# Swapping the rows of k and q for the rotation with small transfers, and the convolution of three blocks ahead of the softmax

## The chip, the cores and the metric

The kernel runs on all 8 cores of one Trainium2 chip. Each core computes 128 of the 1,024 output tokens and nothing is exchanged between cores. The metric is the device time in microseconds of the slowest core; smaller is better. Each core has five engines that run their own instruction lists: TensorE (PE, with weight loads shown as PEld), VectorE (DVE), ScalarE (ACT), GpSimd (POOL) and SyncE (SP). SP issues all transfers of this kernel. Engines meet through semaphores.

## The reference, cut to what matters

One layer of a hybrid block: a state-space scan and a sliding-window attention read the same normalized input, then a gated FFN follows.

```
h    = rmsnorm(x);  z, xbc, dt, q, k, v = split(h @ W_in)
xbc  = silu(causal_dwconv(xbc, conv_w) + conv_b)        # 4 taps; x, B, C of the scan
y    = ssd_chunked(xs, softplus(dt + bias), -exp(a_log), B, C) + d_skip * xs
ssm  = rmsnorm(y * silu(z))
q, k = partial_rope(rmsnorm(q)), partial_rope(rmsnorm(k))
attn = softmax_with_sinks(q k^T / 8 over a window of 128) v
x    = x + concat(ssm, attn) @ W_out
x    = x + (silu(dwconv(gate)) * value) @ W_ffn_out     # gate, value = rmsnorm(x) @ W_ffn_in

# partial_rope, first 16 of 64 dims of a head (x1 = dims 0..7, x2 = dims 8..15):
rot  = [x1 * cos - x2 * sin,  x2 * cos + x1 * sin,  the other 48 dims unchanged]
```

## The kernel before, in words

**Layout.** Channels lie on partitions and tokens on the free axis. A tile of k or q has two heads of 64 dims on its 128 partitions, so the rotation needs rows 0 to 7 of a head beside rows 8 to 15, which are other partitions. All weights are streamed in 114 tiles of 128 x 1024 f32 (512 KB) through slots in SBUF; SP issues them in the order of use, and each waits until the tile that had its slot is used up. Slot 0 to 7 serve the first 32 tiles. The first tile of z (`UNIT["z", 0]`, tile 24) waits until block 2's weights are split (L367).

**Order of the work.** Everything is written out by hand, one list for each engine. First windows of k, v, C and q are projected (`windows`, L1157). Then a loop over ten blocks `b` follows: blocks 0 and 1 are B, blocks 2 to 9 are the eight x blocks. In each, TensorE computes a block's two halves of 512 tokens (`block_half`, 24 matmuls each, L1335) and between and after them does small work for older blocks. Half 1 of block b is followed by the transposes of block b-1 (`turn_block`, L1346), which need that block's SiLU. After the loop come z (`late_windows`), the output projections, and the FFN, whose weights SP starts to load once the last half of block 9 is done (L362).

**A block on the other engines.** VectorE reads both halves out of PSUM (`take_half`, L897). ScalarE then computes the convolution's first tap (`conv_begin`, L470), VectorE the other three (`convolve`, L902), ScalarE the SiLU (`silu_x`, L475, at the head of the next block's turn). VectorE also computes segments (L933) and mix weights (`mix_weights`, L941) of block b-3, with exponentials by ScalarE between them, and the products of these go to TensorE (`scan_out`, L1384).

**Attention** is spread over blocks 4 to 9 in three parts: in blocks 4, 6 and 8 TensorE computes scores, VectorE the maxima (`tops`), ScalarE the exponentials (`exps`, L453) and VectorE the probabilities (`probs`, L839 to L841). In blocks 5, 7 and 9 TensorE turns the probabilities (`turn_probs`, L1263), ScalarE copies them (`copy_probT`, L459) and TensorE multiplies them with v (`values`, L1278). Part 0 has one column of probabilities, parts 1 and 2 have eight. In blocks 4, 6 and 8 ScalarE's list has `exps` ahead of `conv_begin`, and VectorE's has `probs` and `mix_weights` ahead of `convolve`.

**The rotation before.** The partner rows come from a matmul with a 128 x 128 signed permutation (`pair`): for k at the end of block 1 (`k_pairs`, L1210), for q in the middle of block 3 (`q_pairs`, L1224, three matmuls, which wait for the decay sums because they write the same PSUM bank). `k_finish` and `q_finish` on VectorE multiply that by the sine and add the product to what GpSimd made with the cosine.

**Around it.** In block 1, `read_b` (L911) writes transposed B over the space of raw k; the step sizes (`decays_end`, from L860) follow it on VectorE and need exponentials of ScalarE (L568). They end in dA, which TensorE's `sum_decays` (L1309) of block 2 needs.

Of the kernel before, what the change touches and what calls it, by code (L numbers as in the profile page):

```python
# [15 lines left out]
F32 = mybir.dt.float32  # L16
# [7 lines left out]
P = 128  # L24
# [93 lines left out]
for _name, _w in (("ident", P), ("ones", P), ("upto", P), ("after", P), ("pair", P), ("half", 2), ("cap6", NE), ("cap7", NE), ("fold", SSM_H)):  # L118
    CST[_name] = slice(_n, _n + _w)
    _n += _w  # L120
# [55 lines left out]
def build():  # L176
# [49 lines left out]
                  ("rest", [P, 2, NKEY], F32), ("qraw", [P, 8 * NQ], F32), ("turned", [P, 2, NKEY], F32), ("qsq", [P, 8 * NQ], F32)],  # L226
# [3 lines left out]
    x_sb, aT, probT, turns, ksq, k_wide, cconv, rest, qraw, turned, qsq = (  # L230
        late[n] for n in ("x_sb", "aT", "probT", "turns", "ksq", "k_wide", "cconv", "rest", "qraw", "turned", "qsq"))
# [39 lines left out]
    ident, ones, upto, after, pair, half, fold = (cst[:, CST[n]] for n in ("ident", "ones", "upto", "after", "pair", "half", "fold"))  # L271
# [31 lines left out]
    pair_ps = [pu[:, 0, 0:8 * QPAD], pa[:, 2, :], pa[:, 3, :]]  # L303
# [13 lines left out]
    k_sq, k_perm, k_ss, k_ms_done, k_widened, k_rs_turned, k_cos, k_done = (  # L317
        sem(n) for n in ("k_sq", "k_perm", "k_ss", "k_ms_done", "k_widened", "k_rs_turned", "k_cos", "k_done"))
    q_sq, q_perm, q_ss, q_ms_done, q_rs_done, q_cos, q_done = (
        sem(n) for n in ("q_sq", "q_perm", "q_ss", "q_ms_done", "q_rs_done", "q_cos", "q_done"))  # L320
# [35 lines left out]
    with ctx, nc.Block() as block:  # L356

        @block.sync
        def _(sp):
# [14 lines left out]

            sp.dma_start(vec[:, 0:NK], vec_d[:, 0:NK]).then_inc(gain_in, 16)
# [15 lines left out]
            for u in range(EARLY_SLOTS, NU):  # L391
                if u == EARLY_SLOTS + 2:
                    x_chunk(3)
                unit(u)
# [7 lines left out]
        def _(act):  # L402
# [147 lines left out]
            for b in range(2 + NK):  # L550
# [26 lines left out]
                if b == 2:  # L577
                    act.wait_ge(rest_sums, 1)
                    nc.scalar.activation(t4[:, 0:PRE_T, :], pa[:, 2, 0:PRE_T * SSM_H].rearrange("p (t h) -> p t h", h=SSM_H), ACT.Exp).then_inc(r_exp, 1)
                if b in (4, 6, 8):  # L580
                    exps((b - 4) // 2)
                conv_begin(b)
# [58 lines left out]
        def _(pool):  # L641
# [38 lines left out]
            for b in range(2 + NK):  # L680
# [17 lines left out]
                if b == 0:  # L698
                    pool.wait_ge(k_ms_done, 1)
# [19 lines left out]
        def _(dve):  # L719
# [76 lines left out]
            def k_finish():  # L796

                dve.wait_ge(k_perm, 1)
                dve.wait_ge(k_cos, 1)
                c.link(nc.vector.tensor_tensor(turned[:, :, :], two(pu[:, 1, :], NKEY), over(k_wave[:, 0, :], 2), ALU.mult))  # L800
                c.link(nc.vector.tensor_tensor(kT[:, :, :], kT[:, :, :], turned[:, :, :], ALU.add))
# [3 lines left out]
            def q_finish(a):  # L805
                q, other = qT[:, part_cols(a)], flat(turned[:, :, :])[:, 0:8 * part_q[a]]
                if a:
                    dve.wait_ge(q_done, a)
                dve.wait_ge(q_perm, a + 1)
                dve.wait_ge(q_cos, a + 1)  # L810
                c.link(nc.vector.tensor_tensor(by_block(other, a), by_block(pair_ps[a], a), part_wave(a, 0), ALU.mult))
# [95 lines left out]
            def read_b(g):  # L907
                dve.wait_ge(turned_x, g + 1)
                dve.wait_ge(k_cos, 1)
                dve.wait_ge(c_conv, 1)  # L910
# [130 lines left out]
            for b in range(2 + NK):  # L1041
# [34 lines left out]
                if b in (4, 6, 8):  # L1076
                    probs((b - 4) // 2)
# [4 lines left out]
                if b < 1 + NK:  # L1082
                    convolve(b)
# [63 lines left out]
        def _(pe):  # L1147
# [60 lines left out]
            def k_pairs():  # L1208
                pe.wait_ge(v_done, 1)
                mm(pu[:, 1, :], pair, flat(kraw[:, :, :]), start=True, stop=True).then_inc(k_perm, 1)  # L1210

            def turn_k_rs():
                pe.wait_ge(k_widened, 1)
                for t in range(2):
# [5 lines left out]
            def q_pairs(a):  # L1220
# [453 lines left out]
```

## Time and profile before

| What | Value |
|---|---|
| Median of 3 runs | 384.26 us (383.66 to 398.88) |
| Profiled execution | 384.35 us |
| Its span on the slowest core | 381.9 us (cores 379.0 to 381.9) |
| TensorE busy | 359.8 us (94%) |
| VectorE, ScalarE, GpSimd busy | 255.3, 190.3, 46.7 us |
| HBM read | 65.38 MB |
| Granted TensorE clock, both dies | 1.000 and 0.996 of full speed |

The profiled execution is one run of the program, shown for its slowest core. A span goes from the first instruction to the last; the time of the execution is 2.45 us longer than it. The engines overlap, so busy times do not add up to the span. Idle time of an engine matters only where somebody waits for that engine afterwards. Start times below are microseconds from the start of the span.

### The profile page before, as it was taken

To read this page: it belongs to the slowest core of one execution; us is meant where nothing else is said; L and a number is where in the kernel's file an instruction comes from. 1 tells how busy PE (TensorE), PEld (TensorE's weight loads), DVE (VectorE), ACT (ScalarE), POOL (GpSimd) and SP (SyncE) were. 2 spreads that over 40 slices of the span, in tenths; PEclk is the share of its full clock that TensorE was granted. 3 is DMA by queue.
4 is the path that set the end of the run, shared out by engine and by line. 5 is a ranking of instruction groups with operands and counts; after the bars stand their busy time and mean duration, and the time that the engine had idled before them with its cause. 6 is when DMAs were issued, how large, how long until landed. Compare 5 with 4: busy or idle time off the path is not lost.

```text
span 381.9 us, 7075 instructions; the slowest of 8 cores (379.0 to 381.9 us)
## 1 busy us (share of the span) xinstructions
PE 359.8 (94%) x2294; PEld 309.6 (81%) x2294; DVE 255.3 (67%) x456; ACT 190.3 (50%) x325; POOL 46.7 (12%) x57
## 2 busy tenths in 40 slices
PE   0999979999999999998999999999999999999995
PEld 0897778878778887886888799999888788889983
DVE  1679893678865775558646773226658788778775
ACT  2165850243434446264527442526656676667652
POOL 1000004600022521202301211201200000000000
PEclk9999989999999999999999999999999999999999
DMA  6999974010110101100110399999898999999101
GB/s 161 283 325 329 336 257 166 0 57 0 55 57 0 57 0 57 56 3 6 50 56 0 120 295 327 336 320 331 268 305 284 302 305 335 322 333 333 69 0 56
DMA packets 18323, 66.36 MB, mean 174 GB/s; under 512 B 2160, under 2 KB 2544, under 8 KB 17904
## 3 DMA queue, kind: packets, MB, share of 16 engines
q1 hardware_dynamic: 18288, 65.91, 53.5%
q8 instruction: 19, 0.31, 0.3%
q14 instruction: 16, 0.13, 0.1%
HBM read 65.38 MB, written 0.52 MB: 173 GB/s over the span
## 4 chain that ended last, share of the span: by engine, by line
PE 60%; DVE 13%; ACT 10%; issue 8%; DMA 7%; DVEq 0%; SPq 0%; ACTq 0%; POOLq 0%
PE ps_proj L1335 19%; PE ps_proj L1157 19%; PE ps_proj L1442 7%; DMA x_sb<-x 5%; PE ps_attn L1468 5%; DVE conv L902 4%; ACT w_hi L408 3%; PE ps_turn L1360 2%; DMA raw<-w 2%; DVE w_lo L725 2%; PE ps_turn L1346 2%; ACT prob L453 2%; PE ps_proj L1255 1%; PE ps_proj L1278 1%; DVE hT L748 1%
## 5 line engine op out<-in xcount | busy, mean ns | idle before, releaser
L1335 PE MATMUL ps_proj<-hT,w_hi 128*128 128x512 f32 x320 | 79.9, 402 | 0.0
L725 DVE TENSOR_TENSOR w_lo<-raw,w_hi 128x1024 fp32r<-128x1024 f32 x54 | 65.9, 1220 | 7.6 <-ACT w_hi L408 4.8
L1335 PEld LDWEIGHTS ps_proj<-hT,w_hi 128*128 128x128 f32 x320 | 58.8, 188 | 14.1 <-issue 1.1
L408 ACT ACTIVATE w_hi<-raw 128x1024 fp32r<-128x1024 f32 x54 | 56.5, 1045 | 2.6 <-DMA raw<-w 2.4
L1157 PE MATMUL ps_proj<-x_sb,raw 128*128 128x136 f32 (+2 forms) x224 | 37.7, 332 | 12.8 <-DMA raw<-w 9.9
L1157 PEld LDWEIGHTS ps_proj<-x_sb,raw 128*128 128x128 f32 x224 | 34.3, 207 | 16.8 <-issue 14.5
L902 DVE SCALAR_TENSOR_TENSOR conv<-pre,vec_sb,conv 128x1024 f32<-128x1024 f32 x30 | 43.7, 1455 | 4.6 <-ACT conv L470 2.1
L1157 PEld LDWEIGHTS ps_proj<-h,raw 128*128 128x128 f32 x352 | 42.6, 190 | 1.9 <-issue 0.2
L1157 PE MATMUL ps_proj<-h,raw 128*128 128x130 f32 x352 | 43.1, 275 | 0.0
L1335 PE MATMUL ps_proj<-hT,w_lo 128*128 128x512 f32 x160 | 40.7, 396 | 0.0
L1335 PEld LDWEIGHTS ps_proj<-hT,w_lo 128*128 128x128 f32 x160 | 30.1, 188 | 7.3
L1468 PE MATMUL ps_attn<-w_hi,hid 128*128 128x512 f32 x88 | 28.4, 405 | 1.7 <-DVE w_lo L725 1.7
L897 DVE TENSOR_TENSOR pre<-ps_proj,rs_x 128x512 f32<-128x512 f32 x20 | 13.6, 686 | 22.3 <-PE ps_proj L1335 21.9
L1442 PE MATMUL ps_proj<-w_hi,h2s 128*128 128x512 f32 (+1 forms) x96 | 25.5, 390 | 0.5 <-ACT w_hi L408 0.5
L470 ACT ACTIVATE conv<-pre,vec_sb 128x1024 f32<-128x1024 f32 x10 | 12.4, 1242 | 22.2 <-DVE pre L897 16.7
L982 DVE SCALAR_TENSOR_TENSOR cv<-gate,vec_sb,cv 128x128 f32<-128x128 f32 x44 | 15.5, 352 | 11.6 <-ACT cv L499 8.7
L475 ACT ACT_TABLE_LOAD x9 | 11.5, 1283 | 22.4 <-DVE conv L902 22.4
L1468 PEld LDWEIGHTS ps_attn<-w_hi,hid 128*128 128x128 f32 x88 | 15.7, 188 | 5.8 <-issue 2.9
L499 ACT ACTIVATE cv<-gate,vec_sb 128x128 f32<-128x128 f32 x22 | 10.8, 491 | 18.3 <-DVE gate L976 18.3
L1442 PEld LDWEIGHTS ps_proj<-w_hi,h2s 128*128 128x128 f32 x96 | 15.9, 188 | 2.9 <-issue 0.6
L665 POOL TENSOR_TENSOR Ce<-Ce,CT 128x260 f32<-128x260 f32 x8 | 8.0, 1003 | 67.8 <-ACT Ce L484 67.8
L1157 PE MATMUL ps_proj<-zy,raw 128*128 128x130 f32 x128 | 15.2, 276 | 0.0
(232 smaller groups left out, 542.1 us busy)
## 6 DMA issues: line engine op xcount, KB each, us to landing
raw<-w SPq DMA_DIRECT2D x114, 512.0 KB, 8.9
x_sb<-x SPq DMA_DIRECT2D x3, 1024.0 KB, 19.8
x_first<-x SPq DMA_DIRECT2D x2, 512.0 KB, 7.3
x_own<-x_ext SPq DMA_DIRECT2D x1, 520.0 KB, 5.6
out<-o SPq DMA_DIRECT2D x2, 256.0 KB, 2.1
cst_sb<-cst SPq DMA_DIRECT2D x1, 459.0 KB, 20.6
vec_sb<-vec SPq DMA_DIRECT2D x1, 145.0 KB, 9.8
S<-pos SPq DMA_DIRECT2D x1, 128.0 KB, 10.9
```

The lines of the kernel that those rows point to most:

```text
L408: nc.scalar.activation(w_hi[buf(n)][:, :], raw[slot(SPLIT[n])][:, :], ACT.Copy).then_inc(w_hi_done, 1)
L470: nc.scalar.activation(conv[b % 2][:, :], pre[:, SSM_CONV - 1:], ACT.Identity, bias=one("conv_b", b), scale=tap(b, SSM_CONV - 1)).then_inc ...
L475: nc.scalar.activation(conv[b % 2][:, :], conv[b % 2][:, :], ACT.Silu).then_inc(silu, 1)
L499: nc.scalar.activation(cv[f % 2][:, :], gate_sb[f % 2][:, HALO:], ACT.Identity, bias=one("ffn_b", f), scale=one("ffn_w", f * FFN_CONV + 2) ...
L725: nc.vector.tensor_tensor(w_lo[buf(n)][:, :], raw[slot(SPLIT[n])][:, :], w_hi[buf(n)][:, :].bitcast(F32), ALU.subtract).then_inc(w_lo_done, 1)
L897: nc.vector.tensor_tensor(pre[:, SSM_CONV - 1 + cols.start:SSM_CONV - 1 + cols.stop], pa[:, n, :], rs_x[:, cols], ALU.mult).then_inc(pre_d ...
L902: ins = nc.vector.scalar_tensor_tensor(conv[b % 2][:, :], pre[:, j:j + L], tap(b, j), conv[b % 2][:, :], ALU.mult, ALU.add)
L982: ins = nc.vector.scalar_tensor_tensor(cv[f % 2][:, :], gate_sb[f % 2][:, j:j + OWN], one("ffn_w", f * FFN_CONV + j), cv[f % 2][:, :], ALU ...
L1157: ins = mm(ps, raw[s][:, k * P:(k + 1) * P], tokens(k), start=k == 0, stop=k == NK - 1)
L1335: ins = mm(pa[:, n, :], weights[wt][:, k * P:(k + 1) * P], hT[:, k, part_, n * 512:(n + 1) * 512], start=k == 0 and wt == "hi" and part_ = ...
L1442: ins = mm(pa[:, 2 + g % 2, 0:width], h2s[:, k, part_, :], w[:, j * width:(j + 1) * width], start=i == 0 and wt == "hi" and part_ == 0 and ...
L1468: ins = mm(pu[:, o_, :], hid[f % DOWN_LAG][:, tok], w[buf(n_)][:, o_ * 512:(o_ + 1) * 512], start=f == 0 and n == 0, stop=last and n == 2)
```

## The change

Four things change.

- The permutation matmuls of k and q are gone, with their matrix in the constant table. Two buffers in SBUF, `kswap` and `qswap`, take the swapped rows. GpSimd clears them in block 0. SP then issues four transfers of eight rows each from raw k into `kswap`, and four from raw q into `qswap`, ahead of the first tile of z. The sign of the sine moves into the table of frequencies.
- `k_finish` and `q_finish` read the swapped rows from SBUF and work in place there. `read_b` waits for k's swap.
- Waits that the permutations carried move: `turn_k_rs` waits for v's copy, part 0 of the scores waits for the decay sums, `q_sums` for k's end.
- In blocks 4, 6 and 8, ScalarE does `conv_begin` ahead of `exps`, and VectorE does `convolve` ahead of `probs`.

```diff
-for _name, _w in (("ident", P), ("ones", P), ("upto", P), ("after", P), ("pair", P), ("half", 2), ...
+for _name, _w in (("ident", P), ("ones", P), ("upto", P), ("after", P), ("half", 2), ...
...
+            def swap_halves(dst, src, landed):
+                for head in (0, HD):
+                    for to, at in ((head, head + RH), (head + RH, head)):
+                        sp.dma_start(dst[to:to + RH], src[at:at + RH]).then_inc(landed, 16)
...
             for u in range(EARLY_SLOTS, NU):
                 if u == EARLY_SLOTS + 2:
                     x_chunk(3)
+                if u == UNIT["z", 0]:
+                    sp.wait_ge(swaps_clear, 2)
+                    sp.wait_ge(taken, 1)
+                    swap_halves(kswap, kraw, k_swapped)
+                    sp.wait_ge(taken, NPAIR)
+                    swap_halves(qswap, qraw, q_swapped)
                 unit(u)
...  ScalarE, block loop
+                conv_begin(b)
                 if b in (4, 6, 8):
                     exps((b - 4) // 2)
-                conv_begin(b)
...  GpSimd, block loop
                 if b == 0:
+                    x_dead(pool)
+                    nc.gpsimd.memset(kswap[:, :, :], 0.0).then_inc(swaps_clear, 1)
+                    wait_used(pool, UNIT["q", 7])
+                    nc.gpsimd.memset(qswap[:, :], 0.0).then_inc(swaps_clear, 1)
                     pool.wait_ge(k_ms_done, 1)
...  VectorE
             def k_finish():
-                dve.wait_ge(k_perm, 1)
+                dve.wait_ge(k_swapped, 64)
                 dve.wait_ge(k_cos, 1)
-                c.link(nc.vector.tensor_tensor(turned[:, :, :], two(pu[:, 1, :], NKEY), over(k_wave[:, 0, :], 2), ALU.mult))
-                c.link(nc.vector.tensor_tensor(kT[:, :, :], kT[:, :, :], turned[:, :, :], ALU.add))
+                c.link(nc.vector.tensor_tensor(kswap[:, :, :], kswap[:, :, :], over(k_wave[:, 0, :], 2), ALU.mult))
+                c.link(nc.vector.tensor_tensor(kT[:, :, :], kT[:, :, :], kswap[:, :, :], ALU.add))
...
             def q_finish(a):
-                q, other = qT[:, part_cols(a)], flat(turned[:, :, :])[:, 0:8 * part_q[a]]
-                if a:
-                    dve.wait_ge(q_done, a)
-                dve.wait_ge(q_perm, a + 1)
+                q, other = qT[:, part_cols(a)], qswap[:, part_cols(a)]
+                dve.wait_ge(q_swapped, 64)
                 dve.wait_ge(q_cos, a + 1)
-                c.link(nc.vector.tensor_tensor(by_block(other, a), by_block(pair_ps[a], a), part_wave(a, 0), ALU.mult))
+                c.link(nc.vector.tensor_tensor(by_block(other, a), by_block(other, a), part_wave(a, 0), ALU.mult))
                 nc.vector.tensor_tensor(q, q, other, ALU.add).then_inc(q_done, 1)
...
             def read_b(g):
                 dve.wait_ge(turned_x, g + 1)
                 dve.wait_ge(k_cos, 1)
+                dve.wait_ge(k_swapped, 64)
...  VectorE, block loop
                 if b in (4, 6, 8):
+                    convolve(b)
                     probs((b - 4) // 2)
...
-                if b < 1 + NK:
+                if b < 1 + NK and b not in (4, 6, 8):
                     convolve(b)
...  TensorE
-            def k_pairs():
-                pe.wait_ge(v_done, 1)
-                mm(pu[:, 1, :], pair, flat(kraw[:, :, :]), start=True, stop=True).then_inc(k_perm, 1)
...
             def turn_k_rs():
                 pe.wait_ge(k_widened, 1)
+                pe.wait_ge(v_done, 1)
...
-            def q_pairs(a):
-                pe.wait_ge(taken, NPAIR)
-                pe.wait_ge(k_done, 1)
-                pe.wait_ge(acs_done, 1)
-                mm(pair_ps[a], pair, qraw[:, part_cols(a)], start=True, stop=True).then_inc(q_perm, 1)
...
             def q_sums():
                 pe.wait_ge(q_sq, 1)
-                pe.wait_ge(q_done, 1)
+                pe.wait_ge(k_done, 1)
...
             def scores(a):
                 if a == 0:
                     pe.wait_ge(q_done, 3)
+                    pe.wait_ge(acs_done, 1)
...  TensorE, block loop
-                if b == 3:
-                    for a in range(3):
-                        q_pairs(a)
...
-                if b == 1:
-                    k_pairs()
...  host: table of frequencies
-    vec[:, VEC["inv_freq"].start] = np.where(d < ROPE, inv_freq[d % RH], 0)
+    vec[:, VEC["inv_freq"].start] = np.where(d < RH, -inv_freq[d % RH], np.where(d < ROPE, inv_freq[d % RH], 0))
```

## Rows read from the trace of the kernel before

**Rows 1.** The page: GB/s moved in 40 equal slices; chain of waits by engine.

```profile
GB/s 161 283 325 329 336 257 166 0 57 0 55 57 0 57 0 57 56 3 6 50 56 0 120 295 327 336 320 331 268 305 284 302 305 335 322 333 333 69 0 56
...
PE 60%; DVE 13%; ACT 10%; issue 8%; DMA 7%; DVEq 0%; SPq 0%; ACTq 0%; POOLq 0%
```

**Rows 2.** Waits of TensorE: who waits, for whom, us in total, times, longest.

```profile
PE ps_turn L1346 <- ACT conv L475: 2.4, 2, 1.7
...
PE ps_proj L1309 <- DVE dA L873: 0.3, 1, 0.3
```

**Rows 3.** Chain of waits in order of time: start, length, what.

```profile
19.16 20.31 DMA x_sb<-x
...
81.67 0.86 PE ps_attn L1210 x2
```

**Rows 4.** DMA issues by tensor: count, KB each, median us to landing.

```profile
raw<-w SPq DMA_DIRECT2D x114, 512.0 KB, 8.9
...
cst_sb<-cst SPq DMA_DIRECT2D x1, 459.0 KB, 20.6
```

**Rows 5.** Timeline of SP's queue, 54 to 95 us: start, length, issues.

```profile
55.94 1.27 SPq L370 DMA_DIRECT2D raw<-w  x3
...
77.61 17.66 SPq L370 DMA_DIRECT2D raw<-w  x2
```

**Rows 6.** Timeline of GpSimd, 0 to 130 us; idle time before and releaser in brackets.

```profile
1.30 0.75 POOL L678 MEMSET acsD<- 128x260 f32 x2
...
62.70 1.67 POOL L645 TENSOR_TENSOR k_rs<-k_ms,power 128x8 f32<-128x8 f32 x1 [60.33 <-DVE k_ms L1056]
```

**Rows 7.** Timeline of all engines in block 1, 83 to 85 us.

```profile
83.37 0.29 ACT L568 ACTIVATE dt<-dt 128x128 f32<-128x128 f32 x1
83.43 0.96 DVE L911 COPY bt<-ps_turn 128x768 f32<-128x768 f32 x1 [0.96 <-PE ps_turn L1346]
84.31 0.22 DVE L860 TENSOR_SCALAR dt<-dt 128x128 f32<-128x128 f32 x1
```

**Rows 8.** Timeline of all engines in block 3, 104 to 117 us.

```profile
104.88 0.61 PE L1353 MATMUL ps_turn<-CT,conv 128*128 128x130 f32 x4
...
107.63 4.31 PE L1335 MATMUL ps_proj<-hT,w_hi 128*128 128x512 f32 x16
...
109.50 0.69 DVE L811 TENSOR_TENSOR turned<-ps_proj,rest 128x512 f32<-128x512 f32 x1 [0.24 <-DVE qT L812]
109.63 1.19 POOL L660 TENSOR_TENSOR acsD<-acsT,cst_sb 48x260 fp32r<-48x260 f32 x2
110.29 1.08 DVE L812 TENSOR_TENSOR qT<-qT,turned 128x512 f32<-128x512 f32 x1
...
116.80 0.18 DVE L1065 TENSOR_SCALAR q_ms<-ps_attn 128x17 f32<-128x17 f32 x1 [2.19 <-PE ps_attn L1237]
```

**Rows 9.** Timeline of all engines in blocks 6 and 7, 167 to 184 us.

```profile
167.17 1.12 DVE L933 SCALAR_TENSOR_TENSOR W<-ps_attn,nacs,cst_sb 128x130 f32<-128x130 f32 x4
...
170.78 1.27 ACT L470 ACTIVATE conv<-pre,vec_sb 128x1024 f32<-128x1024 f32 x1
...
174.31 4.67 DVE L902 SCALAR_TENSOR_TENSOR conv<-pre,vec_sb,conv 128x1024 f32<-128x1024 f32 x3
...
177.81 0.44 PE L1384 MATMUL ps_attn<-W,xall 128*64 128x130 f32 x2
...
178.90 1.09 PE L1263 MATMUL ps_proj<-cst_sb,prob 128*128 128x128 f32 x8
...
181.31 1.01 ACT L459 ACTIVATE probT<-ps_proj 128x1024 f32<-128x1024 f32 x1
...
181.66 1.07 PE L1346 MATMUL ps_turn<-cst_sb,conv 128*128 128x128 f32 x8 [1.67 <-ACT conv L475]
...
182.78 1.58 PE L1278 MATMUL ps_proj<-probT,vt 128*64 128x128 f32 x16
```

**Rows 10.** Timeline of all engines in block 9, 216 to 218 us.

```profile
216.62 1.06 PE L1346 MATMUL ps_turn<-cst_sb,conv 128*128 128x128 f32 x8 [0.75 <-ACT conv L475]
```

More of the change, by code:

```diff
@@ L117 @@
 CST, _n = {}, 0
-for _name, _w in (("ident", P), ("ones", P), ("upto", P), ("after", P), ("pair", P), ("half", 2), ("cap6", NE), ("cap7", NE), ("fold", SSM_H)):
+for _name, _w in (("ident", P), ("ones", P), ("upto", P), ("after", P), ("half", 2), ("cap6", NE), ("cap7", NE), ("fold", SSM_H)):
     CST[_name] = slice(_n, _n + _w)
@@ L225, in build @@
                   ("k_wide", [P, 8, HD], F32), ("was_craw", [P, 2, NC_], F32), ("cconv", [P, 2, NE], F32), ("rest_of_scan", [P, scan_size // 4], F32),
-                  ("rest", [P, 2, NKEY], F32), ("qraw", [P, 8 * NQ], F32), ("turned", [P, 2, NKEY], F32), ("qsq", [P, 8 * NQ], F32)],
+                  ("rest", [P, 2, NKEY], F32), ("qraw", [P, 8 * NQ], F32), ("kswap", [P, 2, NKEY], F32), ("qsq", [P, 8 * NQ], F32),
+                  ("qswap", [P, 8 * NQ], F32)],
                  [(f"xall{n}", [P, NT, P], F32) for n in range(2)]
@@ L229, in build @@
                  + [(f"prob{n}", [P, 8, P], F32) for n in range(2)] + [("probT", [P, 8, P], F32), ("aT", [P, 8, NE], F32)])
-    x_sb, aT, probT, turns, ksq, k_wide, cconv, rest, qraw, turned, qsq = (
-        late[n] for n in ("x_sb", "aT", "probT", "turns", "ksq", "k_wide", "cconv", "rest", "qraw", "turned", "qsq"))
+    x_sb, aT, probT, turns, ksq, k_wide, cconv, rest, qraw, kswap, qsq, qswap = (
+        late[n] for n in ("x_sb", "aT", "probT", "turns", "ksq", "k_wide", "cconv", "rest", "qraw", "kswap", "qsq", "qswap"))
     xall, W, Ce, prob = ([late[f"{n}{i}"] for i in range(2)] for n in ("xall", "W", "Ce", "prob"))
@@ L268, in build @@
     pa, pt, pu = psum("ps_proj", 4), psum("ps_turn", 2), psum("ps_attn", 2)
-    ident, ones, upto, after, pair, half, fold = (cst[:, CST[n]] for n in ("ident", "ones", "upto", "after", "pair", "half", "fold"))
+    ident, ones, upto, after, half, fold = (cst[:, CST[n]] for n in ("ident", "ones", "upto", "after", "half", "fold"))
     caps = [cst[:, CST["cap6"]], cst[:, CST["cap7"]]]
@@ L302, in build @@
     part_wave = lambda a, w: over(q_wave[:, w, a and QPAD + (a - 1) * CHUNK:QPAD + a * CHUNK], 8)
-    pair_ps = [pu[:, 0, 0:8 * QPAD], pa[:, 2, :], pa[:, 3, :]]
     prob_of = [prob[1][:, 0:1, :], prob[0][:, :, :], prob[1][:, :, :]]
@@ L316, in build @@
     angles, waved = sem("angles"), sem("waved")
[L317 to L320, printed above, removed]
+    swaps_clear, k_swapped, q_swapped = (sem(n) for n in ("swaps_clear", "k_swapped", "q_swapped"))
+    k_sq, k_ss, k_ms_done, k_widened, k_rs_turned, k_cos, k_done = (
+        sem(n) for n in ("k_sq", "k_ss", "k_ms_done", "k_widened", "k_rs_turned", "k_cos", "k_done"))
+    q_sq, q_ss, q_ms_done, q_rs_done, q_cos, q_done = (
+        sem(n) for n in ("q_sq", "q_ss", "q_ms_done", "q_rs_done", "q_cos", "q_done"))
     v_turned, v_done, c_conv, c_silu = (sem(n) for n in ("v_turned", "v_done", "c_conv", "c_silu"))
@@ L1580, in constants @@
     cst[:, CST["after"]] = r[:, None] > r[None, :]
-    d = r % HD
-    first, second = r[d < RH], r[(d >= RH) & (d < ROPE)]
-    cst[first + RH, CST["pair"].start + first] = -1.0
-    cst[second - RH, CST["pair"].start + second] = 1.0
     cst[r, CST["half"].start + r // HD] = 1.0
```

## The prediction

> **What bounds the kernel now.** I read the chain of waits first: 60% of it lies on TensorE, 13% on VectorE [rows 1]. So I listed what TensorE waits for. Behind the start two lines of that list touch the edited stretch: 2.4 us in two places for ScalarE (the SiLU of a block, L475, before the transposes of L1346), and 0.3 us for the step sizes (dA) [rows 2]. Elsewhere in the blocks its instructions stand end to end, so a matmul taken out there is worth its time, as long as the next input is already waiting. In the chain in order of time I looked for stretches that the edit touches: the load of the last chunk of x until 39.47 us, then the permutation of k with 0.86 us [rows 3]. The last view is the timeline by block, where I moved each instruction and asked what it meets next.
>
> **The change part by part**, in times of the trace before.
>
> 1. A smaller constant table. 128 columns of 459 KB go: 128 x 128 x 4 B = 65.5 KB [rows 4]. The table is issued ahead of the chunk of x that ends the start [rows 3], and both share the queue. At the 325 to 336 GB/s of the slices in which that chunk moves (the third to the fifth of 9.55 us) [rows 1] that is 0.2 us. Bounds 0 and 0.3; I take **0.2**.
>
> 2. Clearing and swapping. GpSimd's clearing of 260 columns takes 0.75 / 2 = 0.375 us, so 512 and 1,088 columns take 0.74 and 1.57 us [rows 6]. The second waits for the last q window; the load that waited for the same event went out at 55.94 [rows 5], so the clearing ends near 57.6, 5 us before GpSimd's next work at 62.70 [rows 6]. SP's queue then issues eight transfers. Three issues took 1.27 us, so eight take 3.4 us; SP's next load (z0) went out only at 77.61, held by a split of weights [rows 5], so nothing behind the swaps on SP is late. No transfer inside SBUF is in the trace. A weight tile took 8.9 us to land, the slowest kind of transfer 20.6 [rows 4]. With k's four issued by 59.3, the ends are at once and 79.9; I take the 8.9, because three weight tiles stand ahead in the queue: 68.2. First needed is k's swap at 83.43, in the copy that overwrites raw k (L911) [rows 7]. Cost **0**; the cover is 15 us, and 3.5 us even at the slowest row.
>
> 3. Block 1: k's permutation leaves TensorE. The transposes of block 0 start 0.86 us earlier [rows 3], and VectorE, which idled 0.96 us for them before L911 [rows 7], copies earlier. What is late next is ScalarE: the step sizes need its exponential (L568), which ends at 83.37 + 0.29 = 83.66. VectorE's L860 started at 84.31 and can start near 83.76 [rows 7]. The chain behind it ends in dA, for which TensorE already waits [rows 2]. So of 0.86 only 84.31 - 83.76 = **0.55** passes; the bounds are 0.55 and 0.86.
>
> 4. Block 3: three permutations of q leave. TensorE began the last matmuls ahead of the gap at 104.88 for 0.61 us (to 105.49) and the block's second half at 107.63 [rows 8]. It overlaps neighbouring groups by some 0.07 us, so the half can start at 105.42: **2.2** us. It needs nothing new: its weights and its PSUM half were ready, and the wait for the decay sums has gone to the scores of block 4. The price on VectorE is that q_finish keeps its six operations, one operand now from SBUF. Beside GpSimd's work of 109.63 to 110.82 a multiplication that reads PSUM took 0.69 us, and the addition behind it, with two inputs in SBUF, 1.08 [rows 8]. If all four operations of 512 columns were stretched by that 0.39, q_finish would end 1.6 us later; the other bound is nothing. It is covered: VectorE then idles 2.19 us for the sums of q (L1065) [rows 8], and that end is set by TensorE. The Trainium skill (SBUF — State Buffer, on the shared GpSimd/VectorE port) says more than this row: with two SBUF inputs VectorE blocks fully against a GpSimd operation that reads SBUF. The 1.08 agrees with it; by the rule the multiplications, which read PSUM before, block too, and the sum is unchanged while the 2.19 us of cover hold. If the cover were gone, the price would be up to 1.6 us; that end is in the range.
>
> 5. Blocks 6 and 8: convolution first. In block 6 VectorE's segments end at 167.17 + 1.12 = 168.29, but the convolution ran from 174.31 for 4.67 us, because ScalarE put its first term (L470) behind the exponentials, at 170.78 [rows 9]. With the first term right after the block's second half is read, the convolution can run from 168.3 to 173.0, 6 us earlier, and the SiLU ends well before TensorE needs it. So the idle times of 1.67 us (block 7) and 0.75 us (block 9) before L1346 go [rows 9, 10]. What is late next is the copy of the transposed probabilities (L459). TensorE turns them until 178.90 + 1.09 = 179.99; ScalarE's copy takes 1.01 us [rows 9], a semaphore on either side some 0.3 us together, so the values product starts near 181.33 instead of 182.78 [rows 9]: 1.45 us, not 1.67. The same 0.2 off the other gives 0.55. Sum **2.0**, bounds 0 and 2.4. Of the moved work, probabilities and mix weights now stand behind the convolution. In the old order they lay between the end of the exponentials (170.78) and the convolution (174.31), 3.5 us with a wait for ScalarE in it; behind it they end by 173.0 + 3.5 = 176.5, against the scan product at 177.81 that needs the mix weights [rows 9]: cover 1.3 us. Block 4 has one column of probabilities and showed no idle time: 0.
>
> Sum: 0.2 + 0.55 + 2.2 + 2.0 = **4.95 us**. The profiled execution took 384.35 us (span 381.9 and 2.45 around it), so 379.4. The median of the three runs is 384.26, 0.09 below it, which I leave out. All four gains lie ahead of the FFN, whose weights are issued once the last block is done, so its whole stream moves along, but for the 0.55 of block 9.
>
> **Rivals.**
>
> *The reorder only swaps waits.* TensorE finds the mix weights or the transposed probabilities late where it found the SiLU late. For it: all three chains end within 5 us in block 7, and GpSimd may stretch the probabilities. Against: 1.3 us of cover by the rows. Gain 2.95, so 381.4. Chance 0.15.
>
> *The change does not do what it says in block 3:* TensorE's gap stays, since the wait for decay sums or finished k only moves to the next instruction (sums of q, decays). Against: the decays are spread by GpSimd from 109.63 [rows 8], and TensorE would ask for them at about 111.7. Gain 4.95 - 2.2 = 2.75, so 381.6. Chance 0.08.
>
> *Slower: the swaps land late.* One mechanism: transfers of eight rows pass one after the other instead of together. k's four at 8.9 us each behind 59.3 land at 94.9, and the copy L911, due at 82.6 after step 3, holds decays, convolution and TensorE for 12.3 us: 384.35 - 4.95 + 12.3 = 391.7. It decides from a landing later than 82.6 + 4.95 = 87.5, where the time would be that of before. Against: weight tiles overlap in the queue, and 32 rows are little. The Trainium skill (DMA: Bandwidth & Descriptors, HWDGE ordering) says that each DMA engine takes its descriptors in ring order; that would put the swaps behind the three weight tiles, as costed, and not behind each other by more than their own bytes. No run here shows a swap. Chance 0.04.
>
> *More gain than counted.* Each step reaches its upper bound: the step sizes follow TensorE fully, and the copy of the probabilities hides: 0.3 + 0.86 + 2.2 + 2.4 = 5.8, so 378.6. Chance 0.13; over 7.7 us (2%) would need idle time that the list of waits does not hold: 0.04 more.
>
> **How the numbers follow.** My forecast, 379.4, has 0.56. The two smaller gains reach to 381.6, the larger to 378.6; with a run-to-run uncertainty of about 0.7 us on either side (384.26 - 383.66 = 0.6 between two runs shown) the range is 377.8 to 382.3. It leaves out the late swaps and the gain over 2%. Two per cent is 7.7 us, about what a measurement of this kernel can tell from no change: 376.6 to 391.9. Faster by more: 0.05, with 0.01 of the larger gain's tail. Slower by more: swaps that land later than 95.2, 0.02, and 0.01 for what I don't see. Within: 0.92.
>
> **What would show each step.** Step 1: the last chunk of x lands 0.2 us earlier. Step 2: swaps land before 80 us and L911's successor waits for TensorE, not for a DMA. Step 3: the step sizes' chain starts about 0.75 us earlier with step 1. Step 4: no gap ahead of block 3's second half, which starts near 104.7. Step 5: TensorE shows no wait for ScalarE's SiLU in blocks 7 and 9, and the values products start right behind the copy. The prediction is wrong if a DMA releases VectorE in block 1, if TensorE waits for mix weights (L941's successor), or if the FFN's first gate starts less than 3 us earlier than before.

## The result, and the profile after

The changed kernel takes 378.19 us (median of four runs, 377.94 to 379.05) against 383.66 and 384.26 in the two undisturbed runs of the kernel before. By the ratio of these runs it is 0.9852 of the kernel before, 95% interval 0.9832 to 0.9871: 5.7 us faster, and the whole interval lies clear of no change. Some executions had cores at a lower granted clock; here and below only executions, and single cores in them, without that are compared, unless a sentence says otherwise.

The page of the profiled execution (379.05 us, span 377.5 us on core 3), first the engines and TensorE's granted clock in 40 slices, then the chain of waits by engine:

```profile
PE 356.8 (95%) x2286; PEld 308.4 (82%) x2286; DVE 255.1 (68%) x456; ACT 191.1 (51%) x325; POOL 49.4 (13%) x59
...
PEclk9999989999998999999999999999999999999999
...
PE 72%; DMA 7%; DVE 7%; issue 6%; ACT 6%; SPq 0%; DVEq 0%; ACTq 0%; POOLq 0%
```

TensorE's share of the chain went from 60% to 72%, VectorE's from 13% to 7% [rows 1]. Two slices show an 8 for the clock. They come back in the last section.

What TensorE waits for from the last input windows to the FFN (who, for whom, us in total, times, longest):

```profile
PE ps_proj L1173 <- DVE bt L790: 2.9, 1, 2.9
PE ps_proj L1317 <- DVE dA L887: 0.9, 1, 0.9
PE ps_proj L1286 <- ACT probT L471: 0.5, 2, 0.3
```

The 2.4 us for ScalarE's SiLU [rows 2] are gone. So is a third wait of that stretch that [rows 2] does not list, 0.4 us of q's first permutation (L1224) for the decay sums. In their place are 0.5 us for the copy of the turned probabilities, and the wait for dA grew from 0.3 to 0.9 us.

The swaps and what waits for them, in the timeline (start, length, engine, instructions, idle time before in brackets):

```profile
49.43 0.53 POOL L712 MEMSET kswap<- 128x512 f32 x1 [47.07 <-DVE hT L766]
...
55.30 1.01 POOL L714 MEMSET qswap<- 128x1088 f32 x1 [5.34 <-PE ps_proj L1173]
...
56.69 3.41 SPq L379 DMA_DIRECT2D kswap<-bt  x4
60.20 2.66 SPq L379 DMA_DIRECT2D qswap<-qraw  x4
76.92 17.27 SPq L371 DMA_DIRECT2D raw<-w  x2
...
82.34 0.96 DVE L926 COPY bt<-ps_turn 128x768 f32<-128x768 f32 x1 [0.54 <-issue]
...
82.69 0.29 ACT L580 ACTIVATE dt<-dt 128x128 f32<-128x128 f32 x1
83.22 0.22 DVE L874 TENSOR_SCALAR dt<-dt 128x128 f32<-128x128 f32 x1
...
89.08 0.43 PE L1317 MATMUL ps_proj<-dA,cst_sb 128*128 128x96 f32 x2 [0.93 <-DVE dA L887]
```

Eight issues in 6.2 us, nothing behind them until 76.92, and read_b (L926) is released by no DMA. In the packets of the transfers k's rows move from 62.43 to 64.82 us and q's from 62.78 to 65.50; the last of the semaphore events by which k's four report their end comes at 65.61.

The place of q's old permutations in block 3, and q_finish (L825, L826) beside GpSimd:

```profile
103.79 0.61 PE L1361 MATMUL ps_turn<-CT,conv 128*128 128x130 f32 x4
...
104.15 3.99 PE L1343 MATMUL ps_proj<-hT,w_hi 128*128 128x512 f32 x16
...
107.19 0.69 DVE L826 TENSOR_TENSOR qT<-qT,qswap 128x512 f32<-128x512 f32 x1
107.43 1.47 POOL L686 TENSOR_SCALAR xd<-conv,vec_sb 128x130 f32<-128x130 f32 x1 [34.78 <-ACT conv L487]
107.79 0.69 DVE L825 TENSOR_TENSOR qswap<-qswap,rest 128x512 f32<-128x512 f32 x1
...
108.58 0.69 DVE L826 TENSOR_TENSOR qT<-qT,qswap 128x512 f32<-128x512 f32 x1
...
113.00 0.18 DVE L1080 TENSOR_SCALAR q_ms<-ps_attn 128x17 f32<-128x17 f32 x1 [2.18 <-PE ps_attn L1244]
```

The second half of block 3 starts before the small matmuls ahead of it are done, where it had stood 2.14 us behind them [rows 8]. Its 16 matmuls take 3.99 us, before they took 4.31.

Blocks 6 and 7:

```profile
165.95 4.05 DVE L916 SCALAR_TENSOR_TENSOR conv<-pre,vec_sb,conv 128x1024 f32<-128x1024 f32 x3
...
170.49 1.23 DVE L855 TENSOR_TENSOR prob<-prob,inv 128x1024 f32<-128x1024 f32 x1
170.57 1.71 POOL L677 TENSOR_TENSOR Ce<-Ce,CT 128x260 f32<-128x260 f32 x1 [12.64 <-ACT Ce L496]
...
171.64 1.20 DVE L956 TENSOR_TENSOR W<-W,cb 128x520 f32<-128x520 f32 x1
...
175.55 0.44 PE L1392 MATMUL ps_attn<-W,xall 128*64 128x130 f32 x2
...
177.56 1.04 PE L1354 MATMUL ps_turn<-cst_sb,conv 128*128 128x128 f32 x8
177.82 1.03 ACT L471 ACTIVATE probT<-ps_proj 128x1024 f32<-128x1024 f32 x1 [4.86 <-PE ps_proj L1271]
...
179.00 1.22 PE L1286 MATMUL ps_proj<-probT,vt 128*64 128x128 f32 x13 [0.27 <-ACT probT L471]
```

The convolution (L916) begins 8.4 us earlier than before [rows 9], on a core that at that point is 2.3 us ahead (its scan product at 175.55, before at 177.81). The block's transposes (L1354) have no idle time before them any more. The mix weights (L956) are ready at 172.84, 2.7 us ahead of the scan product that reads them.

### The profile page after: what moved, and what is told of

The parts are those of the page before. It is cut to its first block, busy times and chain, and to the rows that moved or that the text cites. A ratio compares the mean times of both kernels' runs of the same rounds, so it can differ in the third digit from the quotient of the medians.

```text
span 377.5 us, 7069 instructions; the slowest of 8 cores (371.9 to 377.5 us)
## 1 busy us (share of the span) xinstructions
PE 356.8 (95%) x2286; PEld 308.4 (82%) x2286; DVE 255.1 (68%) x456; ACT 191.1 (51%) x325; POOL 49.4 (13%) x59
## 4 chain that ended last, share of the span: by engine, by line
PE 72%; DMA 7%; DVE 7%; issue 6%; ACT 6%; SPq 0%; DVEq 0%; ACTq 0%; POOLq 0%
PE ps_proj L1343 29%; PE ps_proj L1173 19%; PE ps_proj L1450 7%; DMA x_sb<-x 5%; PE ps_attn L1476 5%; ACT w_hi L420 3%; PE ps_turn L1368 3%; DMA raw<-w 2%; PE ps_turn L1354 2%; DVE w_lo L741 1%; PE ps_attn L1392 1%; PE ps_proj L1263 1%; PE ps_proj L1286 1%; PE ps_attn L1394 1%; DVE hT L764 1%
## 5 line engine op out<-in xcount | busy, mean ns | idle before, releaser
L1343 PE MATMUL ps_proj<-hT,w_hi 128*128 128x512 f32 x320 | 81.1, 407 | 0.0
L1343 PEld LDWEIGHTS ps_proj<-hT,w_hi 128*128 128x128 f32 x320 | 59.9, 192 | 14.0 <-issue 0.6
L1173 PE MATMUL ps_proj<-x_sb,raw 128*128 128x136 f32 (+2 forms) x224 | 36.7, 326 | 13.1 <-DMA raw<-w 10.2
L1173 PEld LDWEIGHTS ps_proj<-x_sb,raw 128*128 128x128 f32 x224 | 33.5, 203 | 16.8 <-issue 14.8
L916 DVE SCALAR_TENSOR_TENSOR conv<-pre,vec_sb,conv 128x1024 f32<-128x1024 f32 x30 | 42.1, 1403 | 4.5 <-ACT conv L482 2.0
L677 POOL TENSOR_TENSOR Ce<-Ce,CT 128x260 f32<-128x260 f32 x8 | 9.2, 1149 | 73.8 <-ACT Ce L496 73.8
```

The source lines that it names most:

```text
L916: ins = nc.vector.scalar_tensor_tensor(conv[b % 2][:, :], pre[:, j:j + L], tap(b, j), conv[b % 2][:, :], ALU.mult, ALU.add)
L1173: ins = mm(ps, raw[s][:, k * P:(k + 1) * P], tokens(k), start=k == 0, stop=k == NK - 1)
L1343: ins = mm(pa[:, n, :], weights[wt][:, k * P:(k + 1) * P], hT[:, k, part_, n * 512:(n + 1) * 512], start=k == 0 and wt == "hi" and part_ = ...
```

## The experiments

Every run was read in two stretches that hardly scatter: **the blocks**, from the start of the first to the start of the last of the 480 block matmuls, and **the part behind**, from there to the first value matmul of the FFN. On cores with undisturbed clock they lie within 0.05 us of the kernel's median; only the part behind scatters a little more in e1 (59.59 to 59.76), e3 and e9 (0.1). The start of the first block matmul scatters by 1.5 us and more from core to core, because it hangs on when x arrives from HBM; it is treated apart. The expectations of e1 to e4 measure the blocks to the end of the last matmul, 0.39 us later (158.15 for 157.76, 153.5 for 153.11). Here are the stretches of the kernel before, core 0, its first line with the first start (53.1), its second with the last start (210.9); the third begins with the first value matmul:

```profile
L1335 PE MATMUL ps_proj<-hT,w_hi x320: 390/397/797, 53.1 to 209.0; 128*128 128x512 f32 x160
...
L1335 PE MATMUL ps_proj<-hT,w_lo x160: 390/397/401, 57.0 to 210.9; 128*128 128x512 f32 x160
...
L1442 PE MATMUL ps_proj<-w_hi,h2s x96: 278/394/481, 270.5 to 353.8; 128*128 128x512 f32 x80, 128*128 128x256 f32 x16
```

and the same three lines of the changed kernel, core 0 (durations ns: shortest/median/longest; first and last start):

```profile
L1343 PE MATMUL ps_proj<-hT,w_hi x320: 390/397/501, 50.9 to 202.2; 128*128 128x512 f32 x160
...
L1343 PE MATMUL ps_proj<-hT,w_lo x160: 390/397/403, 54.8 to 204.0; 128*128 128x512 f32 x160
...
L1450 PE MATMUL ps_proj<-w_hi,h2s x96: 278/395/481, 263.1 to 346.3; 128*128 128x512 f32 x80, 128*128 128x256 f32 x16
```

Blocks 210.9 - 53.1 = 157.8 against 204.0 - 50.9 = 153.1; behind them 59.6 against 59.1. The FFN takes 105.2 us in both, from its first value matmul to its last matmul. Read from the trace to 0.01 us:

| Kernel | Blocks | Part behind |
|---|---|---|
| before | 157.76 | 59.62 |
| swaps alone (e1) | 154.65 | 59.62 |
| new order alone (e2) | 156.22 | 59.00 |
| changed | 153.11 | 59.00 |
| changed, k by matmul (e3) | 153.50 | 58.70 |
| changed, q by matmul (e4) | 155.82 | 59.00 |

**Swaps alone, and the new order alone.** Each is the kernel before with one part of the change. The edits here and below are shown against the changed kernel, shortened.

```diff
 e1: ScalarE (here) and VectorE (left out) keep the old order
-                conv_begin(b)
                 if b in (4, 6, 8):
                     exps((b - 4) // 2)
+                conv_begin(b)
 e2: the permutations of k and q, their matrix and their waits stay as before
-                dve.wait_ge(k_swapped, 64)
+                dve.wait_ge(k_perm, 1)
```

> The swaps without the new order of blocks 4, 6 and 8. Measured on TensorE from the first matmul of block 0 to the last of block 9, which took 158.15 us before and 153.5 after. Theory (the two parts add up, each by what TensorE no longer does or waits for): the swaps are worth 0.4 + 2.7 = 3.1 us, so 155.05, with 1.6 us of waiting for ScalarE's SiLU in block 7 as before; whole time about 0.9% below the kernel before. Rival (the gain comes from the new order, the matmuls taken out are hidden behind VectorE's late sums): under 1 us, so 157.2 or more.

> The new order of blocks 4, 6 and 8 without the swaps. Theory: the same stretch takes 158.15 - 1.55 = 156.6 us, the stretch from there to the first value matmul of the FFN 58.65 instead of 59.25, whole time about 0.55% below the kernel before. Rival (the order only moves the wait on to the mix weights or the turned probabilities): 158.0 or more and 59.2.

The lines of e1 (core 0), first and last start, and its waits:

```profile
L1342 PE MATMUL ps_proj<-hT,w_hi x320: 390/397/500, 52.3 to 205.0; 128*128 128x512 f32 x160
...
L1342 PE MATMUL ps_proj<-hT,w_lo x160: 390/397/403, 56.1 to 206.9; 128*128 128x512 f32 x160
```

```profile
PE ps_turn L1353 <- ACT conv L487: 2.4, 2, 1.7
PE ps_proj L1316 <- DVE dA L887: 0.8, 1, 0.8
```

and of e2 (core 1):

```profile
L1336 PE MATMUL ps_proj<-hT,w_hi x320: 390/397/799, 53.3 to 207.6; 128*128 128x512 f32 x160
...
L1336 PE MATMUL ps_proj<-hT,w_lo x160: 390/397/400, 57.1 to 209.5; 128*128 128x512 f32 x160
```

The swaps give 157.76 - 154.65 = 3.11 us, all in the blocks. The order gives 157.76 - 156.22 = 1.54 there and 59.62 - 59.00 = 0.62 behind. The parts add: 3.11 + 1.54 = 4.65 = 157.76 - 153.11. With the old order the 2.4 us for the SiLU are back, so it is the order and nothing else that removes them. The whole times, 379.64 and 381.42 us for e1 and 381.71 and 381.84 for e2 beside a single undisturbed 386.04 of the kernel before, are too few to split a few us.

**k's swap, and q's, taken back.** The changed kernel with one of them again as a matmul with the permutation, which puts its matrix back into the table.

```diff
 e3
+                if b == 1:
+                    k_pairs()
 e4
+                if b == 3:
+                    for a in range(3):
+                        q_pairs(a)
```

> The changed kernel with k permuted by a matmul again (and its table columns back), q still by transfers. Theory (the step sizes hang on ScalarE's exponential, so most of k's 0.86 us is lost again): the block stretch takes 153.5 + 0.4 = 153.9 us, and TensorE waits 0.3 us for the step sizes instead of 0.9. Rival (k's matmul counts fully): 154.4.

> The changed kernel with q permuted by three matmuls again, k still by transfers. Theory (these matmuls and their wait hold TensorE 2.4 us and the next group of block 3 another 0.3): the block stretch takes 153.5 + 2.7 = 156.2 us. Rival (as the prediction sized it, the gap of 2.2 us alone): 155.7.

The waits of e3 (core 1), and the block matmuls of e4 (core 0):

```profile
PE ps_proj L1286 <- ACT probT L469: 0.5, 2, 0.3
PE ps_proj L1317 <- DVE dA L884: 0.3, 1, 0.3
```

```profile
L1346 PE MATMUL ps_proj<-hT,w_hi x320: 390/397/799, 52.1 to 206.1; 128*128 128x512 f32 x160
...
L1346 PE MATMUL ps_proj<-hT,w_lo x160: 390/397/403, 56.0 to 208.0; 128*128 128x512 f32 x160
```

q's swap is worth 155.82 - 153.11 = 2.71 us, k's 153.50 - 153.11 = 0.39. With k by matmul the wait for dA is 0.3 us, with the swap 0.8 to 0.9: of the 0.86 us of matmul some 0.5 become wait. Behind the blocks e3 is 0.30 shorter than the changed kernel: it lacks an idle time of TensorE of 0.36 us (L1423, for VectorE) there. That is not the price of k's swap: the kernel before and e2 permute k by a matmul too and have this idle time, and the swaps alone change nothing behind the blocks (59.62 in e1 as before). Why e3 lacks it stays open. The longest block matmul is the mark of q's permutations: 792 to 800 ns in the kernels with them (before, e2, e4), 500 to 505 in those without, on cores with full clock in the blocks.

**Swaps issued 20 us later**, behind the first tile of z.

```diff
+                unit(u)
                 if u == UNIT["z", 0]:
                     ...
-                unit(u)
```

> The changed kernel with one edit: SyncE issues the eight swap transfers behind the first tile of z instead of ahead of it. In the changed kernel that tile goes out at 76.9 us of the profiled core and read_b, which overwrites raw k, starts at 82.34, so the swaps' cover shrinks from some 22 us to about 2. Theory (small transfers pass together and land a few microseconds behind their issue; cover made them free): k's four are issued by about 80.5 and land by 82 to 84.5, so from first to last block matmul 153.1 us become 153.1 to 155.5, with VectorE's read_b released by a DMA. Rival of the prediction (transfers of eight rows pass one after the other, 8.9 us each): k's swap lands at about 77.3 + 4 x 8.9 = 113 and the blocks take 30 us longer. Second rival (landing does not matter at all even here): 153.1 with no wait for a DMA on VectorE.

Core 0 of that run, whose granted clock was full in the stretch shown and lower behind the blocks, as on most of cores 0 to 3 of this run and the next three, all of one chip:

```profile
77.25 2.79 SPq L379 DMA_DIRECT2D kswap<-bt  x4
...
80.14 2.62 SPq L379 DMA_DIRECT2D qswap<-qraw  x4
...
82.18 0.96 DVE L926 COPY bt<-ps_turn 128x768 f32<-128x768 f32 x1 [0.55 <-issue]
```

Blocks 153.12: nothing lost, and read_b waits for no DMA, as the second rival had it. k's packets moved from 80.02 to 81.07 us, and the last event of its four came at 81.42, 0.8 us ahead of the copy at 82.18. In the changed kernel the cover is 82.34 - 65.61 = 16.7 us; the swaps hide with that and with 0.8. From the first issue to the last event k's four took 81.42 - 77.25 = 4.2 us, where one after the other at 8.9 us would be 35.6: that rival is out. The Trainium skill (SBUF — State Buffer, "The DMA setup-cost knee") gives every transfer a fixed cost of about 2 us whatever its size. The trace agrees for k's last transfer, 2.00 us from its issue at 79.42 to its event; q's last, issued at 82.14, with twice the bytes, took 2.8 us, and its last packet ended after 2.07.

**The table behind x.** The constant table is loaded behind the last chunk of x, six times the bytes that step 1 took out of the queue.

```diff
-            sp.dma_start(cst[:, :], cst_d).then_inc(cst_in, 16)
             ...
                 if u == EARLY_SLOTS + 2:
                     x_chunk(3)
+                    sp.dma_start(cst[:, :], cst_d).then_inc(cst_in, 16)
```

> The changed kernel with one edit: the load of the constant table (395 KB) is issued behind the last chunk of x instead of ahead of two weight tiles and that chunk. It multiplies step 1, which was to take 65.5 KB out of the queue ahead of that chunk. Theory (the chunk waits for every byte ahead of it): the chunk and with it the first block matmul come 395 KB / 330 GB/s = 1.2 us earlier on the median of the cores, 53.5 to about 52.3 us, and the time falls by 1.2, 378.2 to 377.0. Rival (the start is set by other work than that chunk's landing, or the order in the queue does not matter since the transfers pass side by side): the first block matmul stays at 53.5 and the time within 0.5 us of 378.2. From the first block matmul on nothing changes: 153.1, 59.0 and 105.2 us for blocks, the part between, and the FFN.

The mark is the start of ScalarE's last square of x (L428), mean over eight cores. With the large table it is 40.18, 39.86, 39.64 and 39.48 us in the four kernels that have it (before, e2, e3, e4), mean 39.79; with the small one 39.29, 39.43, 39.53, 39.18, 39.58 and 39.06 (changed, e1, e5, e7, e8, e10), mean 39.35; with the table behind x 37.94, 37.88 and 38.02 (e6, e9, e11), mean 37.95. So 395 KB are 1.40 us, the theory's 1.2 and a little, and 65.5 KB of them 0.23; the direct difference of 0.44 carries a scatter of 0.2 to 0.3 from run to run. The first block matmul did not follow on that chip: the median of its eight cores is 54.7 us here, against 55.1 (e5), 54.1 (e7) and 55.5 (e8). On six of the cores it came 14.2 us and more behind that square here, where 13.4 is the least; what held it stays open. Cores 0 and 1 show 52.34 and 50.88 us, against 54.77, 54.55 (e5), 52.25, 52.59 (e7), 54.99 and 54.45 (e8), but in e5 and e8 both carry a drop of the clock near 50 us that costs 1.67 us (last section). The chip's whole times (400.6 us here, 399 to 400 for its neighbours, all at lower granted clock) show nothing of it either. So the landing came as the theory had it and the blocks stayed at 153.12, but the gain in the first block matmul and in the time failed there; e9 and e11 show the first block matmul move.

**What was named as late next.** e7 copies the turned probabilities in two halves. e8 adds three edits around the step sizes.

```diff
 e7, e8
-                act.wait_ge(prob_turned, a + 1)
-                nc.scalar.activation(probT[:, 0:n, :], marks[:, 0:n, :], ACT.Copy).then_inc(probT_done, 1)
+                for half in range(1 if a == 0 else 2):
+                    ...
+                    nc.scalar.activation(probT[:, cols, :], marks[:, cols, :], ACT.Copy).then_inc(probT_done, 1)
 e8 alone
...  VectorE, within the step sizes, where they need ScalarE
+                convolve(1)
-                if b < 1 + NK and b not in (4, 6, 8):
+                if b < 1 + NK and b not in (1, 4, 6, 8):
...  ScalarE, block 2
+                    nc.scalar.activation(warm[:, :], eps[:, :], ACT.Exp)
...  TensorE, block 2: sums behind half 1 instead of ahead of it
-                if b == 2:
-                    sum_decays(0)
                 ...
                 block_half(b, 1)
+                if b == 2:
+                    sum_decays(0)
```

> The changed kernel with one edit: the transposed probabilities of blocks 7 and 9 are copied out of PSUM in two halves of four columns, the first while TensorE turns the other four. It tests the step that named this copy as what is late next behind the convolution, and priced what stays of the old wait at 0.2 us in each block. Theory: the waits of TensorE for the copy (0.27 us in block 7 of the profiled core, 0.5 us in all) go; blocks 153.1 to 152.85, part between last block and FFN 59.0 to 58.75. Rival (ScalarE has no room there, so that two copies with their fixed cost end later than one): both stay or grow by up to 0.3.

> The changed kernel with the halved copy of the run before, and three edits around blocks 1 and 2: VectorE convolves block 1 ahead of the step sizes' chain, TensorE's sums of the step sizes stand behind half 1 of block 2 instead of ahead of it, and ScalarE loads its table for the exponential before it is asked for. It takes away what step 3 named as late next (the step sizes, for which TensorE waits 0.93 us at the profiled core). Theory: that wait goes, 0.5 to 0.8 us net, and with the halved copy blocks take 152.3 us and the part behind them 58.75; time 378.2 - 1.1 = 377.1. Rival (the decays' chain is late anyway and TensorE meets it in block 3, at the decays or the sums of q): blocks 152.85 and a new wait for the decay sums; time 377.7.

The waits of TensorE in e7 (core 2), then in e8 (core 1):

```profile
PE ps_proj L1320 <- DVE dA L888: 0.8, 1, 0.8
```

```profile
PE ps_proj L1322 <- DVE dA L890: 0.3, 1, 0.3
```

e7: blocks 152.79, 0.32 less, and the copy is no longer waited for. e8: 151.99, another 0.80 less, and of the wait for dA 0.3 us is left; no new wait for the decays, so the rival falls. The wait shrank by 0.5; where the other 0.3 of the 0.80 come from, and which of e8's three edits gives how much, is not shown. The part behind ran at a lower granted clock in these runs; in e9 it is 58.7. So the two waits that the prediction named as left over were the right two: taking them away was worth 1.1 us in the blocks.

**All of it together, and the changed kernel again** (e9 and e11 are e8 with the table behind x; e10 is the changed kernel).

> The changed kernel with all that the earlier runs left on the table: the constant table issued behind the last chunk of x, the copy of the turned probabilities in two halves, and the convolution of block 1 and the sums of the step sizes moved. Theory (the gains of the parts add): blocks 152.0 us against 153.1, the part between the last block and the FFN 58.7 against 59.0, and the last chunk of x lands 1.5 us earlier, of which 0.3 to 1.0 reaches the first block matmul. Together 1.8 to 2.4 us below the changed kernel of the same chip. Rival (the start gives nothing, because the slowest core is one that waits for its weights there, or has a stretch at half clock): 1.4 us below it.

> The changed kernel itself, unedited, beside the kernel before and beside the run before this one. Theory: ratio to the kernel before 0.985 again, that is 5.7 us. Rival (part of the first measurement was the chance of which core was last): 4.65 in the blocks plus 0.6 behind them alone, 5.3 us, ratio 0.986, with 0.4 us for the start not showing.

> The kernel with all that the earlier runs left on the table, once more, for a time of the whole chip beside the kernel before. In the run before, its undisturbed cores had spans of 371.3 us on average (28 spans), those of the changed kernel 374.3 (28) and those of the kernel before 380.3 (52). Theory (the spans carry over to the slowest of eight cores): 374.5 to 376.5 us, 3 us under the changed kernel's 378 and 9 under the kernel before, ratio 0.977. Rival (the slowest core is set by arrival at the start, which the table's place does not mend): 377, ratio 0.982.

Spans of all cores with undisturbed clock, one chip (e9 and e10): before 380.28 ± 0.18 (mean and its standard error, 52 spans), changed 374.29 ± 0.22 (28), all together 371.34 ± 0.20 (28). So the changed kernel gains 5.99 ± 0.3 once more, which rather speaks against the rival's 5.3, and the third kernel another 2.95 ± 0.3, more than the 1.8 to 2.4 of its theory: 1.12 in the blocks, 0.3 behind them (58.66 to 58.76), and the rest at the start, where the theory had granted up to 1.0. There the first block matmul comes at 51.72 us on the mean of eight cores (e11: 51.56) against 53.34 in e10. On e11's chip the spans are 371.72 (38) against 380.69 for the kernel before (58). Undisturbed whole times: 377.90 and 378.02 us for the changed kernel; 374.90 for the third (one run, within its theory's 374.5 to 376.5) beside 384.53 for the kernel before on that chip (one run). The third kernel beats both.

## Why the prediction was right or wrong

The time, 379.4 us with 377.8 to 382.3, was close: 378.19. The sum of gains was 4.95 and 5.7 came. That terms 3 and 5 missed by 0.16 us each, one down and one up, is luck. Step by step:

1. **Table**, 0.2 us: 0.23 by the bytes that e6 moved, 0.44 ± 0.2 directly. Right in mechanism; the start's scatter allows no better.
2. **Swaps** at cost 0: right (e5). Taken were 68.2 us for the landing; the last event of k's four came at 65.61. Issuing took 6.2 us, not 3.4, and clearing 0.53 and 1.01 instead of 0.74 and 1.57; neither met anything.
3. **k out of block 1**, 0.55: 0.39 in the blocks (e3). The path into dA was named rightly, the instruction in it that is late next was not. Counted from the first block matmul (55.62 us before, 54.93 after, on the cores shown), ScalarE's exponential ends at 28.05 in both, as the step said. But VectorE's L874, L860 before, starts 0.23 us behind it and not 0.10 as taken: it starts as before just as read_b is done (83.22 against 82.34 + 0.96 = 83.30). Its start moved from 28.69 to 28.29, the 0.4 of e3. What came late is read_b, which moved by 0.4 us and not by 0.86, behind an idle time of 0.54 us for which the trace names no releaser; its cause is open.
4. **q out of block 3**, 2.2: it is 2.71 (e4), the largest miss. What the step calls a gap is work: TensorE waits 0.41 us for the decay sums and then computes the permutations. In the kernel before, behind the line at 104.88 of [rows 8]:

```profile
105.90 0.41 PE L1224 MATMUL ps_attn<-qraw,cst_sb 128*128 128x64 f32 x2 [0.41 <-DVE acsT L884]
106.24 1.96 PE L1224 MATMUL ps_proj<-qraw,cst_sb 128*128 128x512 f32 x4
...
107.60 0.59 PE L1224 MATMUL ps_proj<-qraw,cst_sb 128*128 128x512 f32 x1
```

Both ends of the 2.2 us were read wrongly. The half does not start 0.07 us before the end of its neighbours but 0.25 us (104.15 against 103.79 + 0.61), so up to its start it is 2.14 + 0.25 = 2.39. And its start at 107.63 was not the end of the permutations: the last of them ran until 107.60 + 0.59 = 108.19, and the half's first matmul, begun beside it, took 0.80 us, in the changed kernel 0.48. So the 16 matmuls took 4.31 us, against 3.99 now. The sum, 2.39 + 0.32 = 2.71, is what e4 shows. Counted in starts it is the same: from the last small matmul to the half's second matmul there are 3.05 us before (105.22 to 108.27) and 0.35 after (104.12 to 104.47).

5. **Convolution first**, 2.0: 1.54 + 0.62 = 2.16. Late next is the copy of the probabilities, as said, with 0.27 us of wait in each block where 0.2 was taken; e7 removes it. The cover of the mix weights was 2.7 us, not 1.3, and that although GpSimd stretched them from 0.70 to 1.20 us: probabilities and mix weights filled less time than the old order had let them spread over.

The sum as measured: 0.39 + 2.71 + 2.16 = 5.26 us between the first block matmul and the FFN, where the prediction had 4.75; with 0.2 to 0.4 at the start 5.5 to 5.7.

**The step that failed** is term 4 of the sum: 2.2 us for q's permutations, where e4 shows 2.71. It took the start of the half behind them as the end of their cost and an overlap of 0.07 us, and the trace shows 0.25 us of overlap and 0.32 us that the half's first matmul lost beside the last permutation. Of the 0.75 us that the sum lacked, 0.5 is this term; the rest would lie at the start, which scatters by as much. A second step failed with it, the one from the sum to the chances. The text took 2% as about what a measurement of this kernel can tell from no change, and put 0.92 on "within 2%", as if a gain of 1.3% would pass for none. The undisturbed runs agree within 0.3%, the interval of the ratio is 0.2% to either side, and the 1.5% is clear of no change. The working itself said so: the range, 377.8 to 382.3, lay whole below the 384.26 of before, and every case but that of the late swaps was a gain. What should have followed is a nearly certain small gain. The list of waits, too, was read short: a third line of it touches the edited stretch, the 0.4 us of L1224 for the decay sums, which lie within term 4.

**The rivals.** Swapped waits (381.4) fell: the waits that remain are 0.5 us, and the mix weights are not among them. The wait that stays in block 3 (381.6) fell by its row. Late swaps (391.7): landing at 65.6 instead of behind 87.5, and e5 shows it free even when issued 20 us later. "More gain than counted" gave 378.6, nearest of all, but for reasons that did not hold: dA is still waited for, longer than before, and so is the copy. The surplus came from term 4. None of the prediction's signs of being wrong came: no DMA releases VectorE in block 1, TensorE does not wait for the mix weights, and the FFN's first gate matmul starts 4.4 us earlier on the cores shown (265.88 against 270.30).

**q_finish beside GpSimd** needed none of the 1.6 us that step 4 kept as a bound. Its operations with two operands in SBUF took 0.69 us each beside GpSimd's L686, and it was GpSimd's instruction that grew, to 1.47 us; the same operation took 0.62 us elsewhere in the trace of before. In block 6 both engines lost: VectorE's L855 began first (170.49) and kept its 1.23 us, GpSimd's L677, begun at 170.57, took 1.71 us instead of the 1.0 of most blocks, and VectorE's L956, begun at 171.64 while L677 ran, grew from 0.70 to 1.20. The Trainium skill (SBUF — State Buffer, "SBUF: two separate sides") says that whichever of the two starts first has the shared port for its whole instruction while the other blocks. Block 6 agrees with it, and so does L826 (107.19) ahead of L686 (107.43); that L825, begun at 107.79 behind L686, was not slowed either, the start times alone do not tell. The prediction had used only half of the rule, as if VectorE were always the one that waits. The 2.18 us of idle time before L1080 show that the cover would have held either way.

## What to carry to other kernels

Price matmuls that are taken out from the last matmul ahead of them to the point where the work behind them is back at its usual spacing: the first matmul behind them starts before they are done, and its start is not the end of their cost (here 0.3 us of 2.7). Look at what the engine does in a stretch before calling it a gap. For each gain name what is late next and read its end, and the instruction ahead of it on its own engine too; the two waits named here were worth another 1.1 us in the blocks when they were removed in turn. And compare a forecast gain with the spread of undisturbed runs, not with a round bound: 1.3% is a sure gain where runs agree within 0.3%.

## What the runs showed of the hardware

Behind the start TensorE idles for VectorE's work on the last chunk of x (the first line of its waits above, 2.9 us on core 3). On some cores the granted clock then falls from full speed to half, 2.4 to 1.2 GHz, between 0.5 us before and 1.4 us after the work is resumed; the 8 in the sixth slice of the page is that. Where it happens, the first block matmul mostly comes 15.1 us behind the last square of x instead of 13.4, so it costs 1.67 us. In the kernel before it happened on 3 of 8 cores, behind waits of 2.9 to 3.1 us, while two others kept their clock behind 2.98 and 3.25 us; in the changed kernel on 4 of 8 cores in each of two profiled runs, behind 1.9 to 3.0 us. With the table behind x the waits were mostly shorter (all but one 2.1 us or less), and none of the 16 cores of e9 and e11 fell there. That would be a part of what these two gain at the start beyond the earlier landing; no run separates it. The second 8, at 113 to 123 us, is another such drop, 1.5 us in block 4, on core 3 alone of that run.
